# Hybrid decoder step on eight cores: raw weight buffers over finished keys, queries and pages, and small moves of work

## The edit

It does the following:

- Three more raw buffers: over `kT` and what follows it (keys, from chunk `C_OUT - 4` until `C_FFN - 1`), over queries (for chunk `C_OUT - 1` alone) and over `pages` (from `C_OUT + 14` until `C_FFN + 38`). The other buffers join one or two chunks later. Turned score weights `wT` and `past` are laid elsewhere to make room.
- The activation's high and low parts lie together by group (`act_parts`).
- `x_mine` and `p_mine` are loaded by GpSimd's queue, earlier in its program, instead of SyncE's.
- VectorE: the second rope and the first past weights one chunk earlier, some small tasks ahead of the low part. ScalarE: the second query root later, the last root in two parts over two chunks.
- TensorE: 9 more matmuls on ones after the first high part of the input is ready.

```diff
@@ -104,9 +104,10 @@
 def scratch_first(c):
-    return c + 1 in WINDOW or c in HASTE
+    return c + 1 in WINDOW or c in HASTE or c in EAGER
+EAGER = [later_than("F", g, 4) - 1 for g in range(NG)]
@@ -123,24 +124,25 @@
-RAW_SLOTS = [("kept", 0)] * 3 + [("decay", C_OUT - 1), ("fa", C_OUT), ("consts", C_OUT - 3), ("fb", C_OUT + 1)]
-RAW_SLOTS += [(f"window {i}", C_OUT + 1 + 3 * i) for i in (1, 2, 3) for _ in range(2)]
-RAW_FROM = [c for _, c in RAW_SLOTS]
-RAW_WHERE = [where for where, _ in RAW_SLOTS]
+RAW_SLOTS = [("kept", 0, C_END)] * 3 + [("decay", C_OUT, C_END), ("fa", C_OUT, C_END), ("consts", C_OUT - 2, C_END), ("fb", C_OUT + 1, C_END)]
+RAW_SLOTS += [(f"window {i}", C_OUT + 3 + 3 * i, C_END) for i in (1, 2, 3) for _ in range(2)]
+RAW_SLOTS += [("keys", C_OUT - 4, C_FFN - 1), ("queries", C_OUT - 1, C_OUT), ("pages", C_OUT + 14, C_FFN + 38)]
+RAW_FROM = [c for _, c, _ in RAW_SLOTS]
+RAW_WHERE = [where for where, _, _ in RAW_SLOTS]
 SPLIT_FROM = [0] * 2 + [C_OUT + 9]
-def ring(first):
+def ring(first, until):
...
     for c in range(C_END):
-        s = min((s for s in range(len(first)) if first[s] <= c), key=lambda s: (-1 if last[s] is None else last[s], s))
+        s = min((s for s in range(len(first)) if first[s] <= c < until[s]), key=lambda s: (-1 if last[s] is None else last[s], s))
...
     return out
-RAW_RING, SPLIT_RING = ring(RAW_FROM), ring(SPLIT_FROM)
+RAW_RING, SPLIT_RING = ring(RAW_FROM, [c for _, _, c in RAW_SLOTS]), ring(SPLIT_FROM, [C_END] * len(SPLIT_FROM))
@@ -164,11 +166,13 @@
...
 PAST_AT = [later_than("K", 1, 4 * _g) for _g in range(NG)]
-PAST_WEIGHTS_AT = [_c + 2 for _c in PAST_AT]
+PAST_WEIGHTS_AT = [PAST_AT[0] + 1, PAST_AT[1] + 2]
+ROPE_AT = [later_than("K", 0, 1), later_than("K", 1, 0) + 1]
+Q_ROOT_AT = [end_of("Qa", 0) + 1, end_of("Qa", 1) + 3]
...
     put_after(PAST_AT[_g] + 1, ("pl", _g, 0), ("pl", _g, 1))
-    put_after(later_than("K", 1, 2 + 4 * _g) - 1, ("sT", _g), ("s5", _g))
+    put_after(PAST_AT[_g] + 3, ("sT", _g), ("s5", _g))
@@ -196,7 +200,7 @@
...
 BANKS = 4
-WARM = 27
+WARM = 27, 9
@@ -296,7 +300,7 @@
 def program(nc, a, o):
-    ctx, mix_ctx, late_ctx, first_ctx, early_ctx, turned_ctx = [ExitStack() for _ in range(6)]
+    ctx, mix_ctx, late_ctx, first_ctx, early_ctx, turned_ctx, keys_ctx = [ExitStack() for _ in range(7)]
@@ -349,9 +353,9 @@
...
     kT = sb("kT", [P, HEADS, SEQ], F32, mix_ctx)
+    past = sb("past", [P, 2, PAST_KEYS], F32, mix_ctx)
...
     score = sb("score", [M, 2, SEQ], F32, mix_ctx)
-    past = sb("past", [P, 2, PAST_KEYS], F32, mix_ctx)
@@ -391,10 +395,13 @@
...
     self_w = gate_place[:, (HEADS + NG * PG) * P:(HEADS + NG * PG) * P + NG * GH * SLOTS].rearrange("p (g j s) -> p g j s", g=NG, j=GH)
-    from_past = past[:, 1, 0:P]
+    past_flat = past[:, :, :].rearrange("p a b -> p (a b)")
+    from_past = past_flat[:, HEADS * P + P:HEADS * P + 2 * P]
+    wT = kT_flat[:, 0:HEADS * TILES * M].rearrange("p (h x) -> p h x", h=HEADS)
     g_silu = gate_place[0:M, 0:HEADS * P]
-    r_sq = past[0:M, :, :].rearrange("p a b -> p (a b)")[:, 0:HEADS * P]
-    a_sq = past[0:M, 0, 0:COLS]
+    r_sq = past_flat[0:M, P:P + HEADS * P]
+    a_sq = past_flat[0:M, P:P + COLS]
@@ -429,8 +436,7 @@
...
     x_mine = sb("x_mine", [M, D], F32, late_ctx)
-    act_hi = sb("act_hi", [P, FT, M], F32R, late_ctx)
-    act_lo = sb("act_lo", [P, FT, M], F32R, late_ctx)
+    act_parts = sb("act_parts", [P, GROUPS_F, 2, CK, M], F32R, late_ctx)
@@ -439,6 +445,13 @@
...
     turned_ctx.close()
+    sb("kept_to_raw", [P, at_tok + TILES * COLS + HEADS * TILES * M], F32, keys_ctx)
+    w_keys = sb("w_raw_keys", [P, CK, COLS], F32, keys_ctx)
+    sb("kept_to_queries", [P, at_qT - words[keys_ctx]], F32, keys_ctx)
+    w_queries = sb("w_raw_queries", [P, CK, COLS], F32, keys_ctx)
+    w_raw += [w_keys, w_queries, pages[:, :, :]]
+    keys_ctx.close()
@@ -517,9 +530,15 @@
...
                 sync.wait_ge(flag("state_out"), 16 * STATE_DMAS * NG)
-            elif RAW_WHERE[s] == "fa":
+            elif RAW_WHERE[s] in ("fa", "queries"):
                 sync.wait_ge(b_full, task("or", NG - 1)[1])
+            elif RAW_WHERE[s] == "pages":
+                sync.wait_ge(b_full, task("ap", NG - 1)[1])
+            elif RAW_WHERE[s] == "keys":
+                sync.wait_ge(b_full, task("sw", HEADS - 1, 1)[1])
@@ -559,13 +578,6 @@
...
                 sync.dma_start(conv_old[:, :, :, :].rearrange("p f s w -> p (f s w)"), a["conv_old"]).then_inc(flag("conv_old_in"), 16)
-            if c == C_OUT + 15:
-                sync.wait_ge(w_used, C_OUT)
-                sync.wait_ge(flag("rnn_mixed"), 1)
-                sync.wait_ge(b_full, task("ap", NG - 1)[1])
-                sync.dma_start(x_mine[:, :], a["x_mine"]).then_inc(flag("x_mine_in"), 16)
-                sync.dma_start(p_mine[:, :], a["p_mine"]).then_inc(flag("p_in"), 16)
@@ -699,7 +711,7 @@
...
                     pe.wait_ge(*read("wT", n * GH + j))
-                    out, w = slice(j * P, (j + 1) * P), kT[:, n * GH + j, :]
+                    out, w = slice(j * P, (j + 1) * P), wT[:, n * GH + j, :]
@@ -822,7 +834,7 @@
...
                     pe.wait_ge(flag("act_ready"), kc + 1)
-                rows_chunk(c, banks[0], act_hi, act_lo, kc == 0, kc == DOWN_CHUNKS - 1, kc * CK)
+                rows_chunk(c, banks[0], act_parts[:, kc, 0], act_parts[:, kc, 1], kc == 0, kc == DOWN_CHUNKS - 1, 0)
@@ -837,8 +849,10 @@
...
         pe.wait_ge(flag("all_ones_ready"), 1)
-        for _ in range(WARM):
-            pe.matmul(B[0][:, 0:P], all_ones, all_ones, start=True, stop=True)
+        for n in WARM:
+            for _ in range(n):
+                pe.matmul(B[0][:, 0:P], all_ones, all_ones, start=True, stop=True)
+            pe.wait_ge(flag("hT_hi_ready"), 1)
@@ -1018,8 +1032,11 @@
...
                     func(u_nat[:, j % 2, :], bank[0:M, :], ACT.Copy, scale=st(ST_OUT + 8, 1, M)).then_inc(free, 1)
+        ple_log = 0
         def later(c):
+            nonlocal ple_log
@@ -1036,7 +1053,7 @@
...
                     func(q_sq, q_x[g], ACT.Square).then_inc(flag("q_squared"), 1)
-                if c == end_of("Qa", g) + 1:
+                if c == Q_ROOT_AT[g]:
@@ -1079,7 +1096,12 @@
...
                 act.wait_ge(flag("ple_sum"), 1)
-                inverse_root(ST_OUT + 9, 1, D, M, "ple_root")
+                x = st(ST_OUT + 9, 1, M)
+                ple_log = step(func(x, x, ACT.Ln, scale=1.0 / D, bias=K("eps")[0:M, :]))
+            elif c == C_PLE + 2:
+                after(ple_log)
+                x = st(ST_OUT + 9, 1, M)
+                func(x, x, ACT.Exp, scale=-0.5).then_inc(flag("ple_root"), 1)
@@ -1090,7 +1112,7 @@
...
                     act.wait_ge(*read("uT", j))
-                    func(act_hi[:, j * CK:(j + 1) * CK, :], actT[:, :, :], ACT.Copy).then_inc(flag("act_hi_ready"), 1)
+                    func(act_parts[:, j, 0], actT[:, :, :], ACT.Copy).then_inc(flag("act_hi_ready"), 1)
@@ -1113,7 +1135,7 @@
...
             elif what in ("kT", "wT", "khT"):
-                out = {"kT": kT[:, n, :], "wT": kT[:, n, 0:TILES * M],
+                out = {"kT": kT[:, n % HEADS, :], "wT": wT[:, n % HEADS, :],
@@ -1157,6 +1179,8 @@
...
                 bank, _ = full(what, *i)
+                if TURNS.index((what, *i)) == 0:
+                    act.wait_ge(lo_ready, C_OUT)
@@ -1378,6 +1402,11 @@
...
             nonlocal k_normed, rnn_normed
+            if c in ROPE_AT:
+                after(k_normed)
+                rope(tok_flat.rearrange("p (t a d) -> p t a d", t=TILES, d=DK),
+                     [y.rearrange("p (t a d) -> p t a d", t=TILES, d=half) for y in k_t],
+                     lambda i: rope_k[:, i, :, :].rearrange("p t (a d) -> p t a d", a=1).broadcast_to([P, TILES, 2 * GH, half]), "k_roped")
@@ -1416,11 +1445,6 @@
...
                     k_normed = step(dve.tensor_tensor(x, x, spread(st(ST_SS, n), P, n, DK), ALU.mult))
-                if c == later_than("K", g, 1):
-                    after(k_normed)
-                    rope(tok_flat.rearrange("p (t a d) -> p t a d", t=TILES, d=DK),
-                         [y.rearrange("p (t a d) -> p t a d", t=TILES, d=half) for y in k_t],
-                         lambda i: rope_k[:, i, :, :].rearrange("p t (a d) -> p t a d", a=1).broadcast_to([P, TILES, 2 * GH, half]), "k_roped")
@@ -1440,17 +1464,16 @@
...
                 dve.tensor_tensor(o_rnn[:, :], o_rnn[:, :], g_silu, ALU.mult).then_inc(flag("rnn_mixed"), 1)
-            elif c in (C_FFN - 1, C_PLE + 1):
-                last = c == C_PLE + 1
+            elif c in (C_FFN - 1, C_PLE):
+                last = c == C_PLE
...
                 j = (c - C_FFN) // FFN_CHUNKS - 1
-                part = slice(j * CK, (j + 1) * CK)
                 dve.wait_ge(flag("act_hi_ready"), j + 1)
-                dve.tensor_tensor(act_lo[:, part, :], actT[:, :, :], act_hi[:, part, :].bitcast(F32), ALU.subtract).then_inc(flag("act_ready"), 1)
```

(12 more changed lines are left out.)

## What the kernel has to compute

```python
h = rms_norm(x, norm_mix); z = h @ w_in        # 2048 x 7168
q_a, k_a, v_a, q_r, f_r, i_r, g_r = split(z)
q_a, k_a = rotary(rms_norm(q_a)), rotary(rms_norm(k_a))
o_att = rms_norm(diff_attention(q_a, k_a, v_a))  # samples: over paged keys and values
o_rnn = rms_norm(hgrn2(q_r, f_r, i_r)) * silu(g_r)
x = x + concat(o_att, o_rnn) @ w_out           # 2048 x 2048
h = rms_norm(x, norm_ffn)
c = causal_conv3(h @ w_gate) + conv_b          # 2048 x 5632
x = x + (silu(c) * (h @ w_up)) @ w_down        # 5632 x 2048
x = x + sigmoid(rms_norm(x, norm_ple) @ w_ple_gate) * (p @ w_ple_proj)
```

## Baseline

| what | value |
|---|---|
| time, median of 3 | 1017.75 us (1015.71 to 1114.1) |
| profiled execution, its time | 1012.75 us |
| span of the slowest core (core 7) | 1011.0 us |
| spans of the 8 cores | 1004.5 to 1011.0 us |
| mean granted TensorE clock, core 7 | 0.992 |
| TensorE / VectorE / ScalarE busy | 97% / 67% / 60% |
| moved by DMA | 247.93 MB, mean 245 GB/s |

### Its profile

How to read it: one execution, slowest core, us unless ns; L and a number is a source line. 1 busy time by engine, 2 the same in 40 slices (tenths; PEclk the granted TensorE clock), 3 DMA queues, 4 the chain that set the end, 5 groups by cost and what they waited for, 6 DMA issues and landing times.

```text
span 1011.0 us, 11328 instructions; the slowest of 8 cores (1004.5 to 1011.0 us)
## 1 busy us (share of the span) xinstructions
PE 983.6 (97%) x4590; PEld 662.1 (65%) x4590; DVE 675.7 (67%) x604; ACT 607.9 (60%) x574; POOL 173.8 (17%) x141
## 2 busy tenths in 40 slices
PE   8999997999999999999999999999999999999987
PEld 7877776777777777777865566666666655555544
DVE  4847266468343583424259899988888777778877
ACT  4664473465332654315367888877888776666675
POOL 0100504110000000000110056666333320000000
PEclk9999998999999999999999999999999999999999
DMA  9636553344423334276889999999999999999993
GB/s 283 206 125 208 193 178 130 125 168 157 155 94 104 125 132 180 84 227 212 278 222 319 342 347 336 334 343 346 332 343 343 332 339 345 341 338 343 346 314 142
DMA packets 37547, 247.93 MB, mean 245 GB/s; under 512 B 5213, under 2 KB 5553, under 8 KB 9140
## 3 DMA queue, kind: packets, MB, share of 16 engines
q1 hardware_dynamic: 33928, 238.71, 69.8%
q0 software_dynamic: 3568, 8.51, 3.0%
HBM read 244.44 MB, written 2.81 MB: 245 GB/s over the span
## 4 chain that ended last, share of the span: by engine, by line
PE 69%; DMA 21%; ACT 4%; DVE 4%; issue 2%; SPq 0%; ACTq 0%; DVEq 0%
PE product L766 27%; PE product L756 9%; PE product L749 9%; PE product L750 9%; PE product L767 8%; DMA w_raw<-in_w_down 7%; DMA w_raw_window<-in_w_ple_gate 6%; DMA w_raw_window<-in_w_down 3%; DMA w_raw_window<-in_w_up 3%; ACT w_hi L891 3%; DVE w_lo L1213 3%; PE scratch L579 2%; DMA w_raw<-in_w_in 1%; PE scratch L615 1%; PE scratch L675 1%
## 5 line engine op out<-in xcount | busy, mean ns | idle before, releaser
L1213 DVE TENSOR_TENSOR w_lo<-w_raw,w_hi 128x2048 fp32r<-128x2048 f32 (+1 forms) x93 | 214.7, 2313 | 185.5 <-ACT w_hi L891 185.3
L891 ACT ACTIVATE w_hi<-w_raw 128x2048 fp32r<-128x2048 f32 (+1 forms) x96 | 177.6, 1851 | 161.4 <-PE product L766 85.8
L1213 DVE TENSOR_TENSOR w_lo<-w_raw_window,w_hi 128x2048 fp32r<-128x2048 f32 (+1 forms) x78 | 177.9, 2292 | 36.6 <-ACT w_hi L891 36.5
L891 ACT ACTIVATE w_hi<-w_raw_window 128x2048 fp32r<-128x2048 f32 (+1 forms) x79 | 146.1, 1860 | 47.6 <-DMA w_raw_window<-in_w_down 21.3
L749 PE MATMUL product<-w_hi,h2T_hi 128*68 128x512 f32 x416 | 164.7, 396 | 0.6 <-ACT w_hi L891 0.5
L750 PE MATMUL product<-w_hi,h2T_lo 128*68 128x512 f32 x416 | 163.9, 394 | 0.0
L766 PE MATMUL product<-w_hi,hT_hi 128*128 128x512 f32 x384 | 154.5, 402 | 3.2 <-ACT w_hi L891 3.2
L766 PE MATMUL product<-w_hi,hT_lo 128*128 128x512 f32 x384 | 152.1, 396 | 0.0
L756 PE MATMUL product<-w_lo,h2T_hi 128*68 128x512 f32 x416 | 113.5, 395 | 1.3 <-DVE w_lo L1213 1.3
L766 PE MATMUL product<-w_lo,hT_hi 128*128 128x512 f32 x384 | 93.5, 396 | 0.0
L766 PEld LDWEIGHTS product<-w_hi,hT_hi 128*128 128x128 f32 x384 | 72.9, 190 | 26.9 <-issue 6.4
(11 more groups left out here) (262 smaller groups left out, 1330.2 us busy)
## 6 DMA issues: line engine op xcount, KB each, us to landing
w_raw<-in_w_in SPq DMA_DIRECT2D x53, 1024.0 KB, 5.9
w_raw_window<-in_w_gate SPq DMA_DIRECT2D x21, 1024.0 KB, 21.8
w_raw_window<-in_w_up SPq DMA_DIRECT2D x21, 1024.0 KB, 21.9
w_raw_window<-in_w_down SPq DMA_DIRECT2D x19, 1024.0 KB, 33.9
w_raw<-in_w_up SPq DMA_DIRECT2D x11, 1024.0 KB, 22.7
w_raw<-in_w_down SPq DMA_DIRECT2D x11, 1024.0 KB, 33.5
w_raw<-in_w_gate SPq DMA_DIRECT2D x9, 1024.0 KB, 18.3
w_raw_window<-in_w_ple_gate SPq DMA_DIRECT2D x7, 1024.0 KB, 30.8
```

The source lines that it names most:

```text
L891: return nc.scalar.activation(out, in_, f, **kw)
L1213: dve.tensor_tensor(flat(lo, c)[:, h:], flat(raw(c), c)[:, h:], flat(hi, c)[:, h:].bitcast(F32), ALU.subtract).then_inc(lo_ready, 1)
```

## Expected

TensorE bounds the kernel to about 540 us, the full weight stream from about 560 us. Gains of 3.1 (buffer), 4 (front waits and clock) and 0.5 (warm-up), about 7.5 us from 1016.5, give 1009 us, range 1002 to 1015.

## On the chip

The edit saved 1.0% of the run time.

The changed kernel took 1005.66 to 1006.51 us and the kernel before 1015.71 to 1017.75 us. Executions in which a die had a lower granted clock are left out of these two ranges and of every ratio, and as cores 0 to 3 had one of about 0.91 in all executions of the last three experiments, these are read from cores 4 to 7 alone. The ratio is 0.9895, with a 95% interval of 0.9866 to 0.9923: about 10.7 us faster, 1%, and within 2%. Its profiled execution took 1005.9 us, with a span of 1004.0 us on core 0, its slowest core.

The account below looks back on a forecast made before the run.

Parts of the forecast that it names:

- The frame: Whole kernel: TensorE's work bounds it to about 540 us, the full weight stream from about 560 us to the end.
- the largest: First stage: TensorE's waits of 3.4 and 1.7 us and about 2 us at low clock; 4 of 7 us gained.
- a second term: Weight stream: one more 1 MB buffer puts it one chunk ahead when it fills up, 3.1 us gained.
- the longer warm-up: First matmuls: at most 2 us to gain, but the first slices are full of DMA; counted 0.5 us.
- the move of the second query root: First stage, ScalarE: activation layout and root moves together counted as 0 us.
- The buffer: Weight stream: one buffer of 1 MB net added, one chunk ahead at 340 GB/s, 3.1 us gained.
- the wait for the last past-page product: SyncE's load queue: x_mine's move removes at most 2 us of blocking, the pages buffer waits likewise; 0 us.
- The strongest way to the other side: Front: reordered VectorE work makes low parts late, the clock drops, new buffers fill later; 1020 us, no chance of its own.
- The layout of the activation: Activation's high and low parts laid together by group: counted as 0 us.
- the split of the last root: ScalarE: covered only by the term for root moves, counted as 0 us.

Follow-up runs that it names:

- the last three experiments: Changed kernel with second query root and second rope put back (1000.8 us), with that root alone put back (997.4), without the 9 added matmuls (993.8); medians, cores 4 to 7.

## Looking back

### Where the prediction was wrong, though its time came near

The forecast was 1009 us, 7.5 us under a base of 1016.5 us, which lies between two times of the kernel before (1015.71 and 1017.75 us). The measured ratio, 0.9895, is about 10.7 us, and the time, some 1006 us, lies inside the range of 1002 to 1015. The frame held: TensorE paces the first 540 us, the weight stream fills up behind it, and what TensorE gains in front the end gains too. The terms did not hold: the largest was counted at less than half of what it gave, and part of this was hidden by a second term that was counted too high. So the nearness of the sum is partly luck.

- **The main cause is the order of the small work in the first stage.** With that order alone put back as it was, and the buffers, the longer warm-up and GpSimd's load of `x_mine` kept, the kernel took 1009.9 us against 998.6 for the changed kernel side by side, ratios to before of 0.9994 and 0.9885. That is 11.0 us of a gain of 11.6.
- **The step that failed is the size of that term: 4 of 7 us were counted, and it gave 10 to 11.** The forecast took the two waits that it had looked up (3.4 us for the second rope, the turning of the keys by position; 1.7 for the past weights) and 2 us at the lower clock, and counted 4 of these 7 us, without a reason why the other 3 should stay. All of it was gained: the changed kernel has no wait of TensorE between 120 and 400 us. Three shorter waits of 0.8 us each, two for the recurrence's turned keys from ScalarE and one for the maxima of the past-page scores from VectorE, went with the same reordering, which the forecast did not count. The waits are 7.5 us together, and TensorE's lead at the feed-forward stage 9.7 us. What the past weights' place and the tasks moved ahead of low parts are worth one by one was not run.
- **The forecast gave the move of the second query root nothing, and that was wrong as a reading of the mechanism.** The second query root on ScalarE is two table loads of 1.28 us and two short operations, 3.0 us in all, that stood ahead of the rounding of a chunk to its high part. VectorE's low part waited for this, and the rope stood behind the low part. With rope and root both put back, TensorE waited 3.7 us for the rope, and on cores 4 to 7 it came to the feed-forward stage 5.1 us later than with the root alone put back; at the end it was 6.0 us in the profiled executions and 3.4 us by the medians of all. With the rope alone put back TensorE waited 0.5 us for it (999.8 us in all), with the root alone not at all. For TensorE's wait either move was enough; the rope in front of the low part fills the time in which VectorE stood idle. The Trainium skill, "ScalarE: Activation LUTs", section "What ACT_TABLE_LOAD costs", puts a switch of tables at about 1283 ns and a drain of about 1380 ns on top. The trace agrees with the first number (1.28 us). With both, an estimate for the root by the page's figures is over 5 us, and here it takes 3.0: the operation behind each load starts as the load ends (loads at 147.70 and 149.31 us, operations at 148.99 and 150.61).
- **The buffer was sized rightly and its gain was lost on the way.** One chunk more was to bring the stream 3.1 us forward. In the change the new buffers gave 1.2 us by the ratios and 1.7 by the medians (1000.3 us without them, 998.6 with them, on two occasions), which is within the noise. The forecast said of the wait for the last past-page product only that it moves from `x_mine` to the pages buffer, 0 us. But it had cost 2.1 us at chunk `C_OUT + 15`, when the product was almost done, and cost 24.2 us now: the queue came to the pages buffer at 480 us, and the product ended at 504 us. With the old order of the small work the wait is 24.2 us as well, so it comes from the new table of buffers and not from TensorE's lead. The queue stood though other buffers came free behind it, the first at about 492 us (the time of that load when the pages buffer joins four chunks later), while the DMA engines idled at 0.19 and 0.37 of their time. With the pages buffer joining four chunks later the kernel took 996.6 us, 3.7 less than with the old table on the same occasion.
- **The head is not settled.** The forecast gave the longer warm-up 0.5 us. The 9 added matmuls keep the clock at 2.4 GHz at 12 to 16 us, where it fell to 0.50, its level of 1.2 GHz, on a core without them. The lead at 122 us was 0.6 us by the means of four cores, and 1.5 us on two of them; the other two had a granted clock of 0.81 from 40 to 52 us in the run with the matmuls. The end came no sooner with them.
- **The strongest way to the other side, low parts made late, did not come.** The layout of the activation and the split of the last root were not run by themselves. With only the old order put back, all other parts of the change together gave 0.6 us (between 2.0 us slower and 3.1 us faster), so none of them is shown to give anything there.

### What to carry to other kernels

Where an engine waits for a small task, follow that task back through each engine's own queue: the idle time may sit one step earlier, on an engine that is itself waiting, and work that is ready can be put into it at little cost. Count all short waits of the bounding engine over the stage, and count them in full if nothing else stands behind them. In an in-order load queue, a new buffer with a late condition must take its turn only when the condition is about to hold; making the queue faster moves that turn forward and can turn a wait of 2 us into one of 24.

### What the runs showed of the hardware that was not expected

- The same kernel ran the saturated weight stream at different rates on two occasions: from 560 to 760 us 335 to 337 GB/s per core in the trace behind the result and 339 to 340 in the later one, with times of 1005.9 and 998.6 us. A difference of 7 us between occasions is thus no difference between kernels. The trace of the kernel before has 340 to 341 GB/s. Laid beside the trace behind the result it shows spans only 6.4 us apart (medians 1006.8 and 1000.4 us), though TensorE's lead at the feed-forward stage is 11.5 us there.
- How long the lower clock lasts behind the same wait differs by core. With the old order, TensorE needed 23.0 us from the past-page turn to the next score product on four cores and 24.6 on the other four, behind the same wait for the rope of 3.4 us; the changed kernel needs 19.3 us.
- Two cores had a lower granted clock for at least 12 us while the others of their die did not. With the second query root alone put back, these are the windows of cores 6 and 7; cores 4 and 5 have 1.00 there.

```profile
40.00:52.00 12.00, 12.00 (x51) 9.77 (x50) 5.65 (x20) 5.00 (x9) 0.00 (x0) 0.81 0.20 79
40.00:52.00 12.00, 12.00 (x51) 9.75 (x50) 8.01 (x22) 5.06 (x9) 0.00 (x0) 0.81 0.27 91
```
